# The memory's sum of squares: from GpSimd and VectorE to GpSimd alone

### Which function is being tuned?

```python
def rmsnorm(x, g):
    xf = x.astype(jnp.float32)
    y = xf * lax.rsqrt(jnp.mean(xf * xf, axis=-1, keepdims=True) + EPS)
    return (y * g.astype(jnp.float32)).astype(x.dtype)

def first_block(x, mem, norm_g, fox_w_in, ..., mem_norm_g, w_mem_kv, w_out, final_norm_g):
    mem_n = rmsnorm(mem, mem_norm_g)
    for i in range(DEPTH):
        ...
        memo = mem_cross_attention(q_mem, mem_n, w_mem_kv[i])   # kv = mem_n @ w_kv
        ...
```

### Which lines change?

VectorE's eight additions go, and so do GpSimd's squares into the shared temporaries. GpSimd now waits until the last low part of the memory is made, squares the first tile into ACC2, and then squares each further tile into one of two halves of vm[1] and adds it to ACC2 itself. Each of its 15 operations waits for the one before it.

```diff
@@ vector @@
         for k in range(8):
             scaled_low("mem", k, MX, P("gm", k), MH, ML)
         feed.unit()
-        for k in range(8):
-            add_square("mem", k, 256, k == 0, k == 7, ACC2)
         feed.unit()
@@ gpsimd @@
         feed.take()
         units(1)
         for k in range(8):
-            q = temp("square", "mem", k)
-            pool.wait_ge(done("mem in", k // 4), temp_free("square", "mem", k))
-            tt(q[:, 0:256], MX[:, k, :], MX[:, k, :], ALU.mult).then_inc(*by_pool("square", "mem", k))
+            q = vm[1][:, k % 2, 0:256] if k else ACC2[:, 0:256]
+            pool.wait_ge(done("mem in", k // 4), done("l", "mem", 7), by_pool.last() if k else None)
+            tt(q, MX[:, k, :], MX[:, k, :], ALU.mult).then_inc(*by_pool())
+            if k:
+                pool.wait_ge(by_pool.last())
+                tt(ACC2[:, 0:256], ACC2[:, 0:256], q, ALU.add).then_inc(*by_pool())
+        by_pool.also("squared", "mem")
         units(6)
```

### Where does the old version spend its time?

The page is one execution under the profiler, slowest core; times in us unless marked ns, Lnnn a source line. Parts: engine busy times, 40 slices in busy tenths (PEclk is TensorE's granted clock), DMA queues, the critical chain, the costliest instruction groups (busy, mean ns, idle before and its releaser), DMA issues.

```text
span 1603.6 us, 21852 instructions
## 1 busy us (share of the span) xinstructions
PE 1585.1 (99%) x8856; PEld 1361.1 (85%) x8856; DVE 993.0 (62%) x1477; ACT 761.7 (47%) x1143; POOL 605.6 (38%) x301
## 2 busy tenths in 40 slices
PE   9999999999999999999999999999999999999998
PEld 6888898888888888888888778889878779999997
DVE  7787867676765365455553767781355785555554
ACT  7534334343433334555556464424435645554544
POOL 1002113221344434455556333353323215555652
PEclk9999999999999999999999999999999999999999
DMA  6464434343366423333333332132112223332321
GB/s 241 149 208 132 125 125 132 125 131 126 113 214 212 152 79 107 105 104 104 104 97 136 125 119 66 53 108 80 40 54 66 79 93 106 104 98 100 105 93 53
DMA packets 54413, 182.95 MB, mean 114 GB/s; under 512 B 6556, under 2 KB 7196, under 8 KB 53928
## 3 DMA queue, kind: packets, MB, share of 16 engines
q1 hardware_dynamic: 54312, 181.55, 34.5%
HBM read 174.42 MB, written 3.96 MB: 111 GB/s over the span
## 4 chain that ended last, share of the span: by engine, by line
PE 89%; DVE 7%; ACT 2%; issue 1%; DMA 0%; SPq 0%; POOL 0%; DVEq 0%; ACTq 0%; POOLq 0%
PE banks L468 87%; PE banks L471 2%; DVE wl L1263 1%; DVE ACC L1299 1%; DVE X L1232 1%; ACT T L2185 0%; DMA maskf<-cst_dram 0%; DVE TM L1844 0%; DVE ada L1232 0%; DVE T L2077 0%; DVE XW L2086 0%; DVE XSL L2104 0%; ACT FHI L2188 0%; ACT Sc L2185 0%; DVE ML L1232 0%
## 5 line engine op out<-in xcount | busy, mean ns | idle before, releaser
L2819 POOL TENSOR_TENSOR wl<-raw,wh 128x1024 fp32r<-128x1024 f32 x139 | 347.0, 2499 | 386.2 <-ACT wh L2188 386.2
L468 PE MATMUL banks<-HH,wh 128*128 128x512 f32 (+2 forms) x944 | 362.3, 386 | 4.2 <-ACT wh L2188 1.5
L468 PE MATMUL banks<-HL,wh 128*128 128x512 f32 (+2 forms) x944 | 353.0, 380 | 0.4 <-DVE HL L1232 0.4
L2188 ACT ACTIVATE wh<-raw 128x1024 fp32r<-128x1024 f32 x246 | 256.7, 1050 | 187.4 <-PE banks L468 180.1
L468 PE MATMUL banks<-HH,wl 128*128 128x512 f32 (+1 forms) x936 | 250.7, 379 | 0.1
L468 PEld LDWEIGHTS banks<-HH,wh 128*128 128x128 f32 (+1 forms) x944 | 177.2, 188 | 42.5 <-issue 3.4
L468 PEld LDWEIGHTS banks<-HL,wh 128*128 128x128 f32 (+1 forms) x944 | 176.7, 188 | 35.7 <-DVE HL L1232 2.2
L468 PEld LDWEIGHTS banks<-HH,wl 128*128 128x128 f32 x936 | 172.3, 188 | 34.4 <-issue 1.0
L468 PE MATMUL banks<-wh,HH 128*128 128x256 f32 x448 | 127.7, 285 | 0.0
L468 PE MATMUL banks<-wl,HH 128*128 128x256 f32 x448 | 126.7, 283 | 0.0
L468 PE MATMUL banks<-wh,HL 128*128 128x256 f32 x448 | 126.7, 283 | 0.0
(11 more groups left out here) (429 smaller groups left out, 3294.6 us busy)
## 6 DMA issues: line engine op xcount, KB each, us to landing
raw<-wst_dram SPq DMA_DIRECT2D x294, 512.0 KB, 3.5
X<-xT_dram SPq DMA_DIRECT2D x8, 512.0 KB, 6.2
CB<-sums_dram SPq DMA_DIRECT2D x12, 256.0 KB, 3.1
D<-dec_dram SPq DMA_DIRECT2D x12, 256.0 KB, 2.8
out_dram<-XT SPq DMA_DIRECT2D x8, 256.0 KB
x_dram<-X SPq DMA_DIRECT2D x3, 512.0 KB, 6.4
QS<-QX SPq DMA_DIRECT2D x24, 64.0 KB, 2.9
KSw<-KX SPq DMA_DIRECT2D x24, 64.0 KB, 2.0
```

Source lines behind the costliest of these rows:

```text
L468: return pe.eng.matmul(dst, w, x, start=start, stop=stop, skip_group_check=True)
L2188: return eng.activation(dst, src, ACT.Copy)
L2819: tt(wl[:, q, :], raw[:, i % NRAW, :], wh[:, q, :].bitcast(F32), ALU.subtract).then_inc(*by_pool("low", u))
```

### What were the times without the change?

| | |
|---|---|
| time, median of 3 runs | 1605.64 us (1604.99 to 1605.68) |
| the profiled execution | 1605.43 us, span 1603.6 us |
| PE busy | 1585.1 us (99%) |
| DVE busy | 993.0 us (62%) |
| ACT busy | 761.7 us (47%) |
| POOL busy | 605.6 us (38%), 301 instructions |
| granted TensorE clock | 1.00 |

### What happened to the run time?

New time over old: 1.0017, so close to no change.

The changed kernel takes 1608.3 us, median of 13 runs (1606.69 to 1610.0); the kernel before takes 1605.53 us in as many (1604.99 to 1605.74). The ratio is 1.0017, 95% interval 1.0009 to 1.0024: slower by 2.77 us, a small but certain loss. The spread grew from 0.75 to 3.3 us. Four of the 13 runs have a mean granted clock of 1.000 and took 1606.69 to 1606.99 us; the other nine have 0.997 to 0.999 and took 1608.02 to 1610.0.

A forecast was written before the change was run, and what follows sets the result against it. TensorE, busy for 99% of the span and without slack, was taken to bound the kernel. Its terms, -0.3 + 0.6 + 0.4 = +0.7 us, gave 1606.3 us, range 1604.7 to 1608.0.

The forecast's parts named there:

- -0.3 for a second stop made shorter: At TensorE's stop until 35.77: freed VectorE starts the low part at about 34.2, not 34.49, shortening it by 0.3 us.
- +0.6 and +0.4 for both stops grown by the hindrance: TensorE's stops until 27.01 and 35.77: low parts slowed beside GpSimd lengthen them by 0.5 to 0.8 and 0.2 to 0.6 us.
- the wait that had been put at nothing: TensorE at the memory's sum: GpSimd's chain ends at 37 to 40, before 40.67, so no stop there.
- the hindrance: GpSimd's chain and VectorE's low parts slow each other, partly by shared access; two low parts take 3 to 4 us, alone 2.35.
- My strongest way to the other side: GpSimd's operations at 1121 ns end at 44.2, TensorE stands 3.5 us at the memory's sum: 1609.8 us; slower class 0.08.

### Why was the prediction wrong?

**The main cause.** The change frees VectorE but makes the sum of squares end too late. GpSimd's chain of 15 operations ran from 24.95 to 41.48 us. TensorE was ready for the sum at 38.73 and stood 2.80 us, which puts the sum 0.86 us later than before; and while it stood its granted clock fell from 1.00 to 0.50, which costs another 2.95 us in the profiled execution. Over all runs the clock's share is smaller: the four of 13 with a mean granted clock of 1.000 are 1.4 us above the kernel before, the median of all is 2.77 us above it. With one tile left out of the sum TensorE stood 1.31 us, the clock stayed at 1.00, and the kernel took 1605.1 to 1606.14 us, the time of before. With a GpSimd made late in the kernel before, and nothing else changed, a stop of 2.93 us brought the clock down and the kernel took 1612.31 us.

**Where the change acts: right.** The prediction placed it in the first 45 us, with TensorE having no slack behind it. Nothing is won or lost later: at TensorE's first product of keys and queries, at 52.46 us in the kernel before and at 56.27 in the changed one, the whole difference of the spans (3.8 us) is there, and in the four experiments too the span differs by what this product's start differs by, within 0.1 us.

**The direction: right by luck; the size: wrong.** Forecast was +0.7 us (1606.3, range to 1608.0), measured +2.77 us (1608.3). Within 0.2% of before was the likeliest class, and it is what came, at 0.17%. But none of the three terms behind the +0.7 came out: -0.3 for a second stop made shorter, +0.6 and +0.4 for both stops grown by the hindrance. Both stops vanished, 0.59 and 1.00 us, so this part of the sum was -1.6 us. The loss came from the wait that had been put at nothing, 2.80 us, and from the clock. By the four runs with a mean clock of 1.000 (1606.69 to 1606.99 us) the wait alone would have left the time inside the forecast range; the clock took it out.

**The step that failed: "GpSimd ends at 37 to 40, before the sum is wanted at 40.67, so that itself stops nothing".** It was wrong on both sides. The chain was put at 0.7 us an operation and 10.5 us in all, with little added for VectorE. With VectorE's low parts replaced by writes that read nothing it did take 11.2 us; beside them it took 16.5, as six operations took about 1.6 us instead of 0.61 to 0.74. And TensorE wanted the sum not at 40.67 but at 38.73.

**Who loses by the hindrance: half wrong.** I saw that the two engines hinder each other, and charged it mainly to VectorE's low parts, with 0.6 and 0.4 us for TensorE's two stops. Measured: three low parts took 1.23, 1.64 and 1.63 us and the three later ones 1.34, 1.25 and 1.66, against 1.22 alone, but TensorE waited at neither of the two places where it had stood before. GpSimd, whose operations are short and depend on each other, carried most of it: +5.3 us on the chain. A square that began at 24.95, 0.07 us behind a low part of 24.88 to 26.11, ended at 26.57, which is 0.46 us behind the low part, less than the 0.61 us a square takes: nearly all of it came after. The Trainium skill, "SBUF — State Buffer", section "SBUF: two separate sides", says that VectorE operations with two operands in SBUF and GpSimd's operations lock a port pair shared by both, that whoever starts first keeps it for the whole instruction, and that the other blocks. The trace agrees in the main with this: each of the six low parts holds up one GpSimd operation, by 0.85 to 1.01 us, which is most but not all of its 1.22 us; and of the five low parts that began while a GpSimd operation was at work three lost about 0.4 us and two 0.03 and 0.12.

**What VectorE gives back: missed.** The prediction gave 0.3 us for a low part that starts earlier, at 34.2 instead of 34.49, because it held its high part to be one of the two that ScalarE makes from 33.08. That was a misreading: it is one of the three that ScalarE makes from 24.12 and has done by 27.06. Two gains were in the trace. Squares no longer ran beside the MLs, so the eight took 3.26 us instead of 3.96 (the 836 ns that I cited for the harm was itself a cost that the change takes away). And VectorE, free of the additions, made a third low part at 27.58 instead of waiting behind them, so that the stop of 1.00 us at 35.77 went as a whole, and not 0.3 us of it. TensorE thus came to the sum 1.94 us earlier (some 0.3 us of it already there at 21.5 us, ahead of the change). That gain only lengthened the stop.

**The clock: not thought of.** My strongest way to the other side had the right mechanism, a late chain and a stop of 3.5 us at the sum (2.80 measured), but only the wait was priced. In the profiled execution the fallen clock costs three times as much as the later sum (2.95 against 0.86 us), at the median of all runs about as much as the rest of the loss (1.3 against 1.4). The spread goes with it: the runs with a mean granted clock of 1.000 took 1606.69 to 1606.99 us, the others 1608.02 to 1610.0. The Trainium skill, "TensorE: Matmul & The Clock Gate", section "What's actually happening", states two levels, 1.2 and 2.4 GHz, chosen by how busy the engine has lately been. The trace agrees: 0.50 and 1.00, and lower only after a stop.

What stays open is why about one run in three has the higher mean clock, and whether its clock stayed up throughout: the one profile of the changed kernel has a fallen clock. Nor was a run made that has the low parts as they are and no stop, which would price the freed VectorE cleanly; the run with zeros for the low parts (sum at 38.91, 1603.74 us) bounds it at 1.8 us.

### What carries over to other kernels?

When a chain of short dependent operations moves to GpSimd, count which two-operand VectorE operations run beside it and add most of the length of one of them for each: here six of them, 1.22 us each alone, turned 11.2 us into 16.5. Compare the end of the chain with the time at which the consumer will arrive after the change, not with the time in the old trace, since the same change may bring it forward (38.73 instead of 40.67). And price a stop of TensorE in two parts: a stop of 1.31 us left the clock up, while one of 2.80 us cost 2.95 us more through the clock in the profiled execution and some 1.3 us at the median of 13 runs.

### What did the runs show of the hardware?

Starting the chain as soon as the memory was there turned the loser round: beside MLs and additions of about its own length, GpSimd took 0.67 to 1.07 us in all but one operation (0.61 to 0.74 alone), and VectorE's MLs went from 0.48 to a median of 0.89 us. Beside long low parts it is the short GpSimd operation that loses 0.85 to 1.01 us and the low part up to 0.4. VectorE writing zeros, with nothing read, left GpSimd at 0.61 to 0.74 us.
